# ScalarE's order of work inside the steps of a chunked gated recurrence (HGRN2)

## What was changed

Within a step ACT now issues the first states, kp, the late sigmoids and the next logarithm, then the emptying of the step's first block, then the copy of the previous job's outputs; with at most one block in the step the copy of the next job's transposes follows there instead of at the start of the next step; then come the second states and the other blocks. No instruction is added, removed or resized.

```diff
+        def khT_early(t):
+
+            return 0 <= t and t + 1 < NJ and len(step.get(t, [])) <= 1
+
...
         for t in range(NJ + 3):
-            if t < NJ:
+            blocks = step.get(t, [])
+            if t < NJ and not khT_early(t - 1):
                 hgrn_khT(l, t)
             if t + 1 < NJ:
                 hgrn_exps(l, t + 1)
-            if ("os", t - 2) in step.get(t, []):
+            if ("os", t - 2) in blocks:
                 hgrn_osq(l, t - 2)
-            if 1 <= t <= NJ:
-                hgrn_take_o(l, t - 1)
             if t < NJ:
                 hgrn_Sb(l, t, 0)
             if t + 1 < NJ:
...
                 hgrn_lnf(l, t + 2)
+            for block in blocks[:1]:
+                hgrn_empty(l, block)
+            if 1 <= t <= NJ:
+                hgrn_take_o(l, t - 1)
+            if khT_early(t):
+                hgrn_khT(l, t + 1)
             if t < NJ:
                 hgrn_Sb(l, t, 1)
-            for block in step.get(t, []):
+            for block in blocks[1:]:
                 hgrn_empty(l, block)
```

## The computation

```python
def hgrn_chunk_scan(q, logf, v, s0):
    # S_t = diag(f_t) S_{t-1} + (1 - f_t) v_t^T,  o_t = S_t^T q_t
    ...
    kc = -jnp.expm1(lf)
    bcum = jnp.cumsum(lf, axis=3)
    ...
    scores = jnp.einsum("bhntk,bhntsk,bhnsk->bhnts", qc, decay, kc)
    o_intra = jnp.einsum("bhnts,bhnsv->bhntv", scores, vc)
    chunk_kv = jnp.einsum("bhnsk,bhnsv->bhnkv", kc * jnp.exp(blast - bcum), vc)
    ...
    s_final, s_starts = lax.scan(step, s0, (chunk_decay, chunk_kv))
    o_inter = jnp.einsum("bhntk,nbhkv->bhntv", qc * jnp.exp(bcum), s_starts)
    ...

o = o_fw + flip(o_bw)
o = o * lax.rsqrt(jnp.mean(o * o, axis=-1, keepdims=True) + EPS)
```

## Baseline

| | |
|---|---|
| time, median of 3 runs | 3086.62 us (3083.07 to 3087.32) |
| the profiled execution: its own time, span of its slowest core | 3087.44 us, 3085.8 us |
| spans of the 8 cores | 3073.6 to 3085.8 us |
| busy: PE, DVE, ACT, POOL | 79%, 48%, 27%, 18% of the span |

### Its profile

The page is one execution under the profiler, slowest core; times in us unless marked ns, Lnnn a source line. Parts: engine busy times, 40 slices in busy tenths (PEclk is TensorE's granted clock), DMA queues, the critical chain, the costliest instruction groups (busy, mean ns, idle before and its releaser), DMA issues.

```text
span 3085.8 us, 37544 instructions; the slowest of 8 cores (3073.6 to 3085.8 us)
## 1 busy us (share of the span) xinstructions
PE 2441.1 (79%) x12408; PEld 1125.9 (36%) x12408; DVE 1488.4 (48%) x1750; ACT 829.0 (27%) x1371; POOL 554.5 (18%) x623
## 2 busy tenths in 40 slices
PE   1577688343999989999987767927199997999997
PEld 0243334121444434444434333402044443444443
DVE  0376567476555542221245664846755554122225
ACT  0555422301222231001134553240022223110113
POOL 2433201000112231001133330100111113100103
PEclk9865599586999999999998658958599999999998
DMA  9200228001686425325331003800156331621603
GB/s 200 30 6 6 33 35 102 0 0 19 90 127 62 48 27 60 28 29 58 55 98 18 6 6 42 96 0 1 10 68 116 34 35 16 70 28 19 67 8 110
DMA packets 267466, 143.67 MB, mean 47 GB/s; under 512 B 193680, under 2 KB 253840, under 8 KB 266256
## 3 DMA queue, kind: packets, MB, share of 16 engines
q0 software_dynamic: 241648, 95.80, 29.4%
q1 hardware_dynamic: 25632, 45.47, 5.0%
HBM read 218.15 MB, written 18.87 MB: 77 GB/s over the span
## 4 chain that ended last, share of the span: by engine, by line
PE 71%; DVE 12%; ACT 7%; issue 6%; DMA 2%; DVEq 0%; POOL 0%; ACTq 0%; POOLq 0%; SPq 0%
PE ps L322 42%; PE ps L1666 10%; PE ps L1530 3%; PE ps L1505 3%; DMA arena<-ada_w 2%; PE ps L1158 2%; PE ps L1159 2%; PE ps L1160 2%; PE ps L491 2%; DVE arena L536 2%; PE ps L783 2%; PE ps L762 1%; DVE arena L1462 1%; DVE arena L1369 1%; PE ps L779 1%
## 5 line engine op out<-in xcount | busy, mean ns | idle before, releaser
L322 PE MATMUL ps<-h,arena 128*128 128x512 bf16 x6144 | 1442.5, 392 | 150.7 <-ACT arena L1417 57.7
L322 PEld LDWEIGHTS ps<-h,arena 128*128 128x128 bf16 x6144 | 606.8, 100 | 925.5 <-issue 267.4
L1695 DVE TENSOR_TENSOR arena<-ps,arena 128x512 bf16<-128x512 f32 x176 | 121.7, 692 | 486.3 <-PE ps L322 481.5
L1666 PE MATMUL ps<-arena 128*128 128x512 bf16 x1408 | 305.5, 379 | 3.8 <-DVE arena L1695 3.8
L1682 ACT ACTIVATE arena<-ps 128x512 f32<-128x512 f32 x176 | 105.1, 598 | 650.5 <-PE ps L322 650.5
L1547 ACT ACTIVATE arena<-ps 128x512 f32<-128x512 f32 x256 | 153.1, 598 | 400.1 <-PE ps L322 386.2
L1563 DVE TENSOR_TENSOR arena<-ps,arena 128x512 f32<-128x512 f32 x192 | 132.8, 692 | 201.5 <-ACT arena L1547 199.9
L310 POOL DMA_DIRECT2D arena<-ffn_w x100 | 90.3, 912 | 672.0 <-PE ps L322 600.0
L1666 PEld LDWEIGHTS ps<-arena 128*128 128x128 bf16 x1408 | 137.5, 98 | 170.8 <-issue 5.6
L1505 PE MATMUL ps<-arena 128*128 128x512 bf16 x384 | 115.5, 383 | 97.4 <-DMA arena<-pool_w 96.5
L1704 DVE SCALAR_TENSOR_TENSOR arena<-ps,mod,arena 128x512 f32<-128x512 f32 x128 | 95.0, 749 | 195.0 <-PE ps L1666 195.0
(11 more groups left out here) (150 smaller groups left out, 2476.3 us busy)
## 6 DMA issues: line engine op xcount, KB each, us to landing
arena<-ada_w POOLq DMA_DIRECT2D x24, 1024.0 KB, 10.8
arena<-ffn_w POOLq DMA_DIRECT2D x88, 256.0 KB, 6.0
arena<-w_in POOLq DMA_DIRECT2D x72, 256.0 KB, 11.1
arena<-xT SPq DMA_DIRECT2D x64, 256.0 KB, 11.7
arena<-ffn_w POOLq DMA_DIRECT2D x8, 1056.0 KB, 14.2
xs<-arena SPq DMA_DIRECT2D x4, 2048.0 KB, 7.0
arena<-xs SPq DMA_DIRECT2D x4, 2048.0 KB, 8.9
yT<-arena SPq DMA_DIRECT2D x32, 256.0 KB, 3.4
```

The costliest lines, as they stand in the source:

```text
L322: inst = pe.matmul(ps[bank][:], lhsT=wt[:, off(kc):off(kc) + 128], rhs=h[:, kc, gsl(g)], start=(kc == 0), stop=(kc == KC - 1))
L1666: inst = pe.matmul(ps[i % 4][:], lhsT=wF2[:, c:c + 128], rhs=ff_a[:, jj, gsl(g)], start=(jj == 0), stop=(jj == 10))
```

## Timing with the edit

New time over old: 0.9852, so faster.

The kernel takes 3040.16 us after the change (median of 4 runs, 3037.28 to 3041.58) against 3086.62 us before (median of 3): 46.5 us less, a ratio of 0.9852 with a 95% interval of 0.9835 to 0.9869.

The account below looks back on a forecast made before the run. No engine was taken as full: chains between ACT, PE and DVE bound the recurrence steps, with ACT's order setting the waits. Terms 3 + 1 + 4 + 4.4 + 1.6 - 1.3 gave about 12.7 us a layer, 25 in two: 3062 us (3051 to 3074).

Parts of the forecast that it names:

- the term for steps 0 to 4: First five recurrence steps of each layer: ACT has idle time, but projection matmuls hold PE; 3 us gained for the five.
- step 15: Last recurrence step: second states come behind a normalisation that waits for DVE and delay the next square; 1.3 us lost.
- the step with four late sigmoids: Step 10: sigmoids and their table loads no longer stand behind the output copy, starting about 4 us sooner; 4 us credited.
- Steps 5 to 9: Middle recurrence steps: 5 to 8 hang on the outputs' square and sum behind DVE's scan, nothing; step 9 gives 1 us.
- The two steps without blocks, 11 and 12: Light recurrence steps: the scan's and chunk products' waits both go, scores start at once; about 2.2 us a step, 4.4 together.
- Step 13 to the end: End of each recurrence: step 13 nothing, step 14 gains 1.6 us from the copy in front, step 15 loses 1.3 us.
- The counter-case: Steps 7, 8, 9 and 15: normalisation's wait for DVE also delays outputs, 4 us each time; 3095 us, chance of slower 0.03.
- TensorE's clock: Follow-up theory, steps 0 to 4: early gain is the clock (0.73 before, 0.87 after), not order; 3040 us, no chance given.

## Review

### Why the prediction was wrong: the right direction, half the size

The prediction was 3062 us, 12.7 us gained in each of the two recurrences; the kernel took 3040.16 us, 24.35 us gained in each.

**The step that failed** is the term for steps 0 to 4. It said that ScalarE has idle time there too, but that the projection matmuls hold TensorE, and so gave 3 us for the five steps. Measured are 11.5 us (2.8 in step 0, 3.8 in step 1, 4.9 in steps 2 to 4). TensorE was not held by projection matmuls there: it waited for ScalarE. The projection blocks of a step go through two PSUM banks in turn, and before the change ScalarE emptied a step's first block only behind the second half of the states, which in step 0 wait for VectorE and in step 1 follow the output copy. The third block's matmuls stood idle for that bank, 5.89 us in step 0 and 3.10 us in step 1 of core 0's trace. The prediction read a step without blocks, a step with sigmoids and step 15, and took the steps with blocks for full without a row of theirs. Of the third thing that the diff moves, the emptying of a step's first block, it priced only what it might cost where that block is a normalisation, and not what it gives where the block is a projection.

**The main cause of what it missed** is that emptying. With every first block put back behind the second states and the rest of the change kept, a recurrence took 224.11 us instead of 212.78, 10.2 of these 11.3 us in steps 0 to 4, and cores 0 to 3 took 3053.6 us instead of 3032.2. With the rest in place this one move is thus worth about 21 of the 46.5 us. Alone on the kernel before, it brought 3086.6 to 3068.4 and 3069.3 us, about 18, and step 0, which has no outputs to copy, went from 15.46 to 13.04 us. With the first blocks put back in steps 0 and 1 alone, cores 0 to 3 took 14.5 us more, and the waits of 5.9 and 3.0 us were there again. The rest of the change is worth 13.0 us a recurrence; that this lies near the 12.7 forecast for the whole is chance, since without steps 0 to 4 the forecast was 9.7.

The order of ScalarE's instructions is why a block that was ready stayed in its bank. The Trainium skill says of this, in PSUM — Partial Sum Buffer, section Engine vs sequencer instructions, that the queue of ScalarE is strictly first in, first out. The trace agrees: before the change the matmuls of step 0's first block had ended by 156.23 us on core 0, and its emptying started at 164.23 us, right behind the second states, for which ScalarE had waited 1.57 us, and not in that wait.

**What held.** Putting the logarithm in front of the output copy was to give 4 us in the step with four late sigmoids; it gave 4.2 (16.39 to 12.21 us). With the output copy alone put back in front, this step took 15.17 us and VectorE's scan waited 6.12 us for the logarithm again. The exact size is in part luck: about 3.0 of the 4.2 us go with the output copy, and 1.2 with the copy of the transposes, to which the forecast gave nothing here (with that one put back alone the step took 13.39 us). In step 15 the second states were to delay the next square by 1.3 us: square and logarithm stand 2.51 us apart instead of 1.31. But this delay shows in no longer time: with the first blocks put back, the stretch from step 13 to the end took 46.92 us, and 46.58 with the change.

**What came out right by luck.** Steps 5 to 9 were to give 1 us, all of it in step 9, and gave 1.3. But step 9 lost 0.4 us (13.86 to 14.24) and step 6, to which the forecast gave nothing, gained 1.8 (20.11 to 18.30).

**What was undersized besides.** The two steps without blocks, 11 and 12, gave 5.95 us and not 4.4. The prediction took the waits of VectorE's scan and of the chunk products, 1.76 and 1.91 us, as one gain of about 2.2 us a step. Putting the output copy back costs the two steps 3.4 us, putting the transposes' copy back 2.6; the two sum to 6.0, so each part has a wait of its own. Step 13 to the end gave 1.3 us and not 0.3.

**The counter-case** was that the normalisation, which waits for VectorE, would delay the second states behind it and make the kernel slower, 3095 us. The mechanism is real and small. Step 9 takes 14.24 us after the change and 12.58 with the first blocks put back, 1.7 us; but steps 5 to 9 together take 75.43 us and 75.66, so nothing of it is left, and nothing like 4 us each time.

**TensorE's clock** is the rival cause, since it changed too, up on some cores and down on others. The stretch from the first exponential of a layer to that of its job 5 (windows: from:to, length, busy us of PE, PEld, DVE, ACT, POOL with instructions, granted clock, DMA share, GB/s), core 0, layer 0, before, after, and with all first blocks put back:

```profile
146.91:207.31 60.40, 44.59 (x344) 27.22 (x345) 43.30 (x62) 32.03 (x57) 24.75 (x28) 0.86 0.02 5
145.49:196.94 51.45, 43.33 (x342) 26.95 (x348) 41.99 (x62) 32.57 (x58) 24.03 (x27) 0.87 0.02 6
146.74:206.91 60.17, 43.17 (x339) 26.99 (x345) 42.20 (x62) 32.64 (x57) 24.40 (x28) 0.86 0.02 5
```

At nearly the same clock the change made the stretch 8.95 us shorter, and putting the blocks back made it as long as before. On core 6, layer 1, before and then after, the clock fell:

```profile
1630.70:1693.99 63.29, 46.46 (x344) 27.53 (x345) 43.36 (x62) 32.05 (x58) 24.60 (x28) 0.81 0.02 5
1603.30:1659.50 56.20, 48.74 (x339) 29.09 (x345) 41.75 (x61) 32.63 (x57) 23.84 (x27) 0.70 0.02 5
```

It went from 0.81 to 0.70 of full speed, TensorE was busy 2.3 us longer, and the stretch still became 7.1 us shorter. So the order makes the difference, and the clock changes its size: steps 0 to 4 of core 0, layer 0, became 10.4 us shorter (63.97 to 53.61) against 11.5 in the mean of two cores and both layers, so about 1 us of that mean may be the clock's, by estimate.

### What to carry to other kernels

When a change reorders one engine, price every instruction that moves, and read a row from each kind of step in which it moves, above all where a finished block sits in a shared PSUM bank: the engine that empties it sets when the next matmul may start. In a strictly ordered queue, an instruction that is ready and frees something belongs in front of one that waits, unless it has a late wait of its own (here the normalisation, which pushed the next square back by 1.2 us in step 15). A busy engine is not a held one: TensorE, busy 44.59 of 60.40 us in the first steps, was waiting for a bank. Not all of that wait is gone: in step 0 TensorE still waits 3.00 us on core 0, for a block whose emptying still stands behind the first states, which wait 3.40 us for VectorE; no run moved it further forward.

### What the runs showed of the hardware that was not expected

The same block ran at different clocks. On core 6, the second `v` block of step 0 of layer 0 (windows: from:to, length, busy us of PE, PEld, DVE, ACT, POOL with instructions, granted clock, DMA share, GB/s), before and then after the change:

```profile
165.00:168.40 3.40, 3.38 (x17) 2.34 (x18) 0.00 (x0) 0.36 (x1) 1.12 (x3) 0.50 0.04 10
```

```profile
161.90:163.70 1.80, 1.80 (x18) 1.61 (x19) 1.80 (x2) 0.70 (x2) 0.55 (x1) 1.00 0.02 5
```

Behind 5.44 us of idle time the same 16 matmuls ran at 0.50 of the full clock, the level of 1.2 GHz, and took 3.57 us; behind 3.00 us they ran at 1.00, the level of 2.4 GHz, and took 1.91 us. On core 0 the block behind 3.00 us of idle time had a granted clock of 0.59 and took 3.09 us, so a shorter wait did not always go with the full clock, and step 0 gained 3.4 us there (15.46 to 12.09) with a block only 0.5 us faster than the 3.57 us before. The idle time was not the only thing that differed: on core 6 the `v` block ahead of it took 2.27 us before the change and 1.92 us after, on core 0 1.92 us both times. Which of these sets the clock was not shown.
